# Retention blocks of a hybrid encoder layer: one 128-column product in place of two 64-column halves

**Trace summary.** How to read it: one execution, slowest core, us unless ns; L and a number is a source line. 1 busy time by engine, 2 the same in 40 slices (tenths; PEclk the granted TensorE clock), 3 DMA queues, 4 the chain that set the end, 5 groups by cost and what they waited for, 6 DMA issues and landing times.

```text
span 1580.9 us, 22962 instructions
## 1 busy us (share of the span) xinstructions
PE 1437.3 (91%) x8096; PEld 1197.5 (76%) x8096; DVE 1096.7 (69%) x1648; ACT 874.7 (55%) x1150; POOL 293.8 (19%) x270
## 2 busy tenths in 40 slices
PE   5999999999957899996999959999999999999992
PEld 4888888888846687775788857788777777877771
DVE  5666765434435666665366669888888888888887
ACT  6434434433435555544344446777777777777765
POOL 0000111111113000000022231532222212322331
PEclk9999999999978999999999979999999999999996
DMA  7232422222122100011555437999999999999997
GB/s 238 87 99 98 135 84 73 89 72 77 48 69 74 41 27 27 27 41 47 173 201 213 170 128 271 383 381 379 377 380 386 385 380 375 386 378 375 385 350 280
DMA packets 79179, 323.69 MB, mean 205 GB/s; under 512 B 13574, under 2 KB 23814, under 8 KB 54530
## 3 DMA queue, kind: packets, MB, share of 16 engines
q1 hardware_dynamic: 62418, 274.63, 46.3%
q0 software_dynamic: 16688, 48.10, 9.9%
HBM read 279.62 MB, written 51.80 MB: 210 GB/s over the span
## 4 chain that ended last, share of the span: by engine, by line
DMA 21%; PE 13%; DVE 10%; issue 5%; ACT 2%; DVEq 0%; ACTq 0%; SPq 0%; POOLq 0%; POOL 0%
DMA plain<-in_w_down 19%; DVE split L1716 8%; PE acc L96 4%; PE acc L98 4%; PE acc L97 4%; PE acc L1912 1%; ACT split L2417 1%; DVE plain L2527 1%; PE acc L1903 1%; ACT shared L1710 1%; DMA s_x_mid<-plain 1%; DMA plain<-s_h_rows,plain 1%; DMA plain<-s_x_mid 0%; DVE shared L1716 0%; PE acc L2325 0%
## 5 line engine op out<-in xcount | busy, mean ns | idle before, releaser
L1710 ACT CAST shared<-plain 128x2048 fp32r<-128x2048 f32 x192 | 365.3, 1915 | 104.4 <-DMA plain<-in_w_up 70.6
L96 PE MATMUL acc<-shared,split 128*128 128x512 f32 x960 | 385.8, 402 | 16.9 <-DVE split L1969 9.7
L98 PE MATMUL acc<-shared,split 128*128 128x512 f32 x960 | 377.0, 393 | 0.0
L1716 DVE TENSOR_TENSOR split<-plain,shared 128x2048 fp32r<-128x2048 f32 x128 | 286.9, 2282 | 0.0
L96 PEld LDWEIGHTS acc<-shared,split 128*128 128x128 f32 x960 | 182.4, 190 | 54.5 <-DVE split L1969 9.9
L98 PEld LDWEIGHTS acc<-shared,split 128*128 128x128 f32 x960 | 181.7, 189 | 39.3
L97 PE MATMUL acc<-split 128*128 128x512 f32 x512 | 200.2, 391 | 0.0
L96 PE MATMUL a_p<-shared,a_xT_hi 128*128 128x512 f32 (+1 forms) x480 | 193.0, 402 | 4.3 <-DVE a_w_lo L690 3.3
L98 PE MATMUL a_p<-shared,a_xT_lo 128*128 128x512 f32 (+1 forms) x480 | 186.1, 388 | 0.0
L97 PE MATMUL acc<-shared,split 128*128 128x512 f32 x448 | 176.3, 394 | 0.0
L1716 DVE TENSOR_TENSOR shared<-plain,shared 128x2048 fp32r<-128x2048 f32 x64 | 145.9, 2281 | 3.9 <-ACT shared L1710 3.9
(11 more groups left out here) (348 smaller groups left out, 2513.2 us busy)
## 6 DMA issues: line engine op xcount, KB each, us to landing
plain<-in_w_gate SPq DMA_DIRECT2D x64, 1024.0 KB
plain<-in_w_up SPq DMA_DIRECT2D x64, 1024.0 KB
plain<-in_w_down SPq DMA_DIRECT2D x64, 1024.0 KB, 10.7
a_x_sb<-in_x SPq DMA_DIRECT2D x24, 512.0 KB, 4.1
s_mid<-a_kv SPq DMA_DIRECT2D x12, 512.0 KB, 2.9
a_kv<-s_mid SPq DMA_DIRECT2D x12, 512.0 KB
plain<-s_mixT SPq DMA_DIRECT2D x12, 512.0 KB, 7.1
plain<-in_x SPq DMA_DIRECT2D x12, 512.0 KB, 3.8
```

The source lines that it names most:

```text
L96: pe.matmul(out, st_hi, mv_hi, start=first, stop=False)
L98: return pe.matmul(out, st_lo, mv_hi, start=False, stop=last)
L1710: eng.copy(self.w_hi[j // 2][:, cols], self.source(j, moved)).then_inc(self.s_whi[j], 1)
L1716: eng.tensor_tensor(self.w_lo[j // 2][:, cols], self.source(j, moved), self.w_hi[j // 2][:, cols].bitcast(F32), ALU.subtract).then_inc(sel ...
```

**Timings so far.**

| | before |
|---|---|
| Median of three runs | 1585.73 us (1582.4 to 1588.08) |
| Profiled execution | 1582.4 us, span 1580.9 us |
| TensorE busy | 1437.3 us, 91% of the span |
| Weight loads of TensorE busy | 1197.5 us |
| VectorE, ScalarE, GpSimd busy | 1096.7, 874.7, 293.8 us |
| Mean granted clock of TensorE | 0.964 |

**Task.**

```python
C = RET_CHUNK                     # 128 tokens
scores = jnp.einsum('bnihd,bnjhd->bnhij', qc, kc) * dmat[None, None]
intra = jnp.einsum('bnhij,bnjhe->bnihe', scores, vc)
s_f = jnp.einsum('bnjhd,bnjhe->nbhde', kc * w_kf[None, None, :, :, None], vc)
s_b = jnp.einsum('bnjhd,bnjhe->nbhde', kc * w_kb[None, None, :, :, None], vc)
st_f = _excl_scan(s_f, jnp.exp(lf * C), reverse=False)
st_b = _excl_scan(s_b, jnp.exp(lb * C), reverse=True)
inter = jnp.einsum('bnihd,nbhde->bnihe', q_f, st_f) + jnp.einsum('bnihd,nbhde->bnihe', q_b, st_b)
return (intra + inter).reshape(B, S, H, dv)
```

**Change tried.** For the states, one matmul of the 128 columns of `kw` for a head takes the place of the two halves. For the outputs, the halves of `sc` and of `qs` are joined in the same way, and the order within a head stays: scores against values first, queries against states second, into the same columns.

```diff
--- before.py
+++ after.py
@@ -369,9 +369,8 @@
                 if t:
                     pe.wait_ge(s_ownev, t)
                 for h in range(HR):
-                    for a in range(2):
-                        ins = pe.matmul(pS[a * DR:(a + 1) * DR, h * DR:(h + 1) * DR], kw[:, h, a, :],
-                                        kv[:, t % 2, 512 + h * DR:512 + (h + 1) * DR], start=True, stop=True)
+                    ins = pe.matmul(pS[:, h * DR:(h + 1) * DR], kw[:, h].rearrange("p a d -> p (a d)"),
+                                    kv[:, t % 2, 512 + h * DR:512 + (h + 1) * DR], start=True, stop=True)
                 ins.then_inc(s_own, 1)
 
             def scores(t):
@@ -400,13 +399,10 @@
                 else:
                     pe.wait_ge(s_vev, N)
                 for h in range(HR):
-                    out = [pO[a * DR:(a + 1) * DR, h * DR:(h + 1) * DR] for a in range(2)]
-                    half = [slice(a * DR, (a + 1) * DR) for a in range(2)]
-                    for a in range(2):
-                        pe.matmul(out[a], sc[:, h % 2, h // 2, half[a]], kv[:, t % 2, 512 + h * DR:512 + (h + 1) * DR],
-                                  start=True, stop=False)
-                    for a in range(2):
-                        ins = pe.matmul(out[a], qs[:, h, half[a]], st[t][:, h, :], start=False, stop=True)
+                    out = pO[:, h * DR:(h + 1) * DR]
+                    pe.matmul(out, sc[:, h % 2, h // 2, :], kv[:, t % 2, 512 + h * DR:512 + (h + 1) * DR],
+                              start=True, stop=False)
+                    ins = pe.matmul(out, qs[:, h, :], st[t][:, h, :], start=False, stop=True)
                 ins.then_inc(s_o, 1)
 
             def turn(t):
```

**Outcome.** The edit cost 1.5% of the run time.

The changed kernel takes 1608.7 us in the median of four runs (1606.0 to 1614.2), against 1585.7 us before (1582.4 to 1588.1). The ratio is 1.0152, with a 95% interval of 1.0137 to 1.0168: slower by some 24 us. In a second set of runs, sent later, the ratio was 1.0141 (1.0124 to 1.0159), some 22 us. The forecast was 1605 us, with a range of 1598 to 1613.

What follows compares the result with a forecast made beforehand. TensorE was taken to bound both loops of the first phase. Terms of 1.0, 5.5, 14.2 and -0.8 us made +19.9 us; on the 1585.7 us median that gives 1605.6, predicted as 1605 us, range 1598 to 1613.

Steps and rivals of the forecast that it cites:

- TensorE bounds both loops, and the phase moves everything behind it: First phase: TensorE busy 153.2 of 155 and 232.1 of 234 us, so any change reaches the span's end at full size.
- Two halves run side by side at 29 ns a record: State and output blocks before: two 64-column halves and their loads run in parallel, 29 ns a record instead of 54.
- A full-width record costs its load: Joined state and output blocks: the 128-column weight load, longer than the multiplication's 54 ns, sets 106 ns a record.
- First state block +1.0: First state block, at half clock: 1.91 us becomes 3.41, less fewer slow matmuls behind; +1.0 us, bounds 0.6 and 1.5.
- Eleven other state blocks +0.50 each: First loop, per tile: 1.70 us in place of 1.08, less edges; net +0.50 us, 5.5 us for eleven.
- Output blocks +1.18 us each: Second loop, per tile: 3.39 us in place of 2.02, less edges; net +1.18 us, 14.2 us for twelve.
- 0.8 us hidden behind tile 10's block: Second loop: the longer output block covers a 0.82 us wait for ScalarE's copy of the queries; -0.8 us.
- The sum: First phase, all block terms less the hidden wait: +19.9 us, lows together 16.8 and highs 24.7.
- The pace of issue: Rival, both blocks: 29 ns is the least issue time, so halving instructions gains 18 us, 1568 us; chance 0.03.
- the hidden load: Rival, both blocks: loads are hidden and multiplication's 54 ns sets the pace; -10 us, 1576 us; chance 0.03.
- serial work: Rival, both blocks: load and multiplication don't overlap, 130 ns a record; +34 us, 1619 us; chance 0.04.
- the absorbing loops: Rival, both loops: ScalarE or VectorE is the hidden bound in some tiles; under 5 us lost, chance 0.03.

Runs made afterwards that it cites:

- e3: Kernel before with the same instructions reordered: all products for rows 0 to 63 first, then those for rows 64 to 127; ratio 1.0161, about +26 us.
- e5: Changed kernel with 32 moving columns instead of 64 in both blocks, all tiles but the first; state block 1.70 us, output block 3.49 us, whole kernel 1623 us.
- e6: Changed kernel with 128 moving columns in both blocks, results partly overwritten, only the first phase read; state block 1.70 us, output block 3.57 us.
- e9: Changed kernel with 256 moving columns in the state block alone, results partly overwritten, only the first phase read; state block 3.26 us.
- e8: The kernel before, unchanged, profiled once more; its next phase starts at 468.8 us against 467.5 in the first profile.
- e4: Kernel before with each product cut in four parts of 32 stationary columns, neighbours in the order; ratio 0.9981, and 0.9979 when timed again.

**Why the prediction was right, and where it was off.**

- *TensorE bounds both loops, and the phase moves everything behind it.* Right. The idle time did not grow in either loop, and the next phase started 20.8 us later by the means.
- *Two halves run side by side at 29 ns a record.* Shown by e3, which took only that away and lost the whole gain. The 29 ns are a mean; the rival took them for an even distance, and records start in pairs.
- *A full-width record costs its load.* Right in kind, shown by e5, e6 and e9. The size was off: I divided the router block's 1.70 us by 16, where the distance between the starts is 111.5 ns and the first one is short. For the state block, just as long as that block, the mistake cancels: 1.70 us forecast and measured. For the output block, with twice the records, it doesn't: 3.39 us forecast, 3.52 measured.
- *First state block +1.0.* Too small. It took 3.44 us (38.75 to 42.19) in place of 1.91, as the doubled price has it, but the slow matmuls behind it did not get fewer: about 0.63 us each, the last of them at 44.47 (at 43.28 before). From the first block's start to the second's it is 15.4 us in both profiles of before and 17.1 and 16.7 after, 1.3 to 1.7 more.
- *Eleven other state blocks +0.50 each.* The block was 1.70 us as forecast, and the edges fell by about 0.11 us. From one block's start to the next in the middle of the loop, 13.55 us became 14.09, 0.54 more. But a wait of 0.95 us at the loop's end (0.78 in e8) and one of 0.20 at its third block were covered, which the sum had at nothing. From the first state block to the first output block, the means of two profiles each are 180.7 and 186.5 us: +5.8 for the 6.5 forecast, with a scatter of 1.7 us within one kernel.
- *Output blocks +1.18 us each.* This term was too small. From one block's start to the next, 21.97 us became 23.31, 1.33 more. Of the 0.15 us beyond the forecast, 0.13 are the price of the record above, and 0.02 are edges that gave back less (0.85 us behind the block in place of 0.80, in part made up in front). The last block, with no projection behind it, cost 1.6.
- *0.8 us hidden behind tile 10's block.* The wait is gone, and the one of 0.21 us behind it too, so about 1 us was hidden. From the first output block to the last the loop grew from 232.26 to 245.81 us, 13.55 us.
- *The sum.* 19.9 us forecast, 20.8 by the two pairs of profiles: 5.8 and 13.55, 1.6 for the last block, and -0.2 as the first block started earlier. That it comes so near is in part luck: the first state block and the output blocks were priced too low, and the covered waits of the first loop were left out. By the ratios it is 22 to 24 us. The rest of the distance of the medians is not placed.
- *The rivals.* The pace of issue fell with e3 and e4, the hidden load with the blocks of the kernel after and e5 to e9 (54 ns never appeared at full width), serial work with e5 and e6, and the absorbing loops with the idle time.

**What to carry to other kernels.**

In this kernel a plain 32-bit product of full width with up to 128 moving columns pays for its weights and not for its columns. Before joining two narrow products into a wide one, read what a full-width one costs somewhere in the same trace, from start to start in the middle of a block, and compare it with what the narrow ones cost together. Narrow products gained here only when neighbours in the list sat in different column groups: the loop order decided, not the count of instructions. The transposes are another matter: those of line 365 load 128 columns in records of 139 ns, and why was not looked into.

**What I had not expected.**

Records in four column groups cost 13.9 ns each on average, half of the mean before, so the issue of records was not the limit in the halves. Under a full-width load of 111.5 ns, up to 128 moving columns cost next to nothing. A block's first distance is 0.03 to 0.06 us, which makes length by count a biased price in short blocks.
